# Sample rows of the second expert table fetched by indirect DMA, prompt rows multiplied in two stationary tiles

### What does this kernel compute?

```python
def block(xb):                                   # xb: tokens x 1024, after RMSNorm
    q = (xb @ w_q).reshape(-1, 8, 2, 128)        # 8 heads, two half queries
    s = einsum('thpc,pnc->thpn', q, sub_keys)    # 128 scores per half
    sv, si = top_k(s, 16)
    cand = sv[:, :, 0, :, None] + sv[:, :, 1, None, :]
    best, flat = top_k(cand.reshape(-1, 8, 256), 16)
    i1, i2 = ...                                 # the two keys of each of the 16
    idx = i1 * 128 + i2                          # expert number, 16384 experts
    gate = softmax(best)
    act = gelu(einsum('thkd,td->thk', u_tab[idx], xb))
    return einsum('thk,thkd->td', gate * act, v_tab[idx])
out = rmsnorm(x + peer(rmsnorm(x)))
```

### What was edited?

The prompt's 256 tokens keep the dense way; the 64 sample tokens keep it for the first table only.

*Second table.* For the sample, the 128 experts of a token are fetched. The sample's selection is packed so that partitions 0 to 63 hold heads 0 to 3 and partitions 64 to 127 heads 4 to 7 of the 64 tokens, 64 experts per partition. The hidden values of the sample (GELU of the first table, before gates) go to DRAM (`h_dram`), 64 DMAs by SP. GpSimd then fetches, per slot j of 64, one hidden value per partition (`hg`) and one row of v_tab per partition (`vg`, 128 x 4 KB, four buffers) by indirect DMA. VectorE multiplies gate and hidden value (`coef`) and adds coefficient times row to `sacc` (one operation of 128 x 1024 per slot), at fixed places between blocks 30 and 124 of its list. At the end four matmuls with parts of the identity add the two halves of the partitions.

*Prompt.* In the second table the coefficients (two tiles of 128 tokens) are stationary and v_tab's pieces of 512 columns move: 12 matmuls per block; the result lies by token, and the transposes are gone. VectorE makes all low halves there.

*First table.* Still 320 columns; pieces are 512 wide, raw tiles are whole blocks (512 KB). GpSimd makes all low halves from the third item of w_q on. Gates are made for 64 groups. The selection of the prompt starts while the queries still run. The three program blocks become one, all loops are written out, and 28 semaphores of the kernel's first block are cleared and used again.

```diff
-        NQ, NA = 16, 48
-        NG = NBLK - NA
+        NQ, NPT, NSM = 2 * PH, SEQ, NS * LS
+        HS = PH // 2
+        NA = 48
+        NG = NPT // 4
+        EXP_AT, RT_AT = 36, 41
+        V_GATHER = 28
+        group_at = {NA + g * (NBLK - NA) // NG: g for g in range(NG)}
...
+        def on_dve(u):
+            n, h = divmod(u, 2)
+            return n < 2 or n >= V0
...
+        J0 = V_GATHER + 2
+        j_at = {}
+        for j in range(NSM):
+            j_at.setdefault(J0 + j * (NBLK - 2 - J0) // NSM, []).append(j)
...
             @block.sync
...
+                def hidden_out(b):
+                    q = b // 2 % 2
+                    sp.wait_ge(gelu_done, b + 1)
+                    sp.dma_start(h_dram[:, b - 1:b + 1, :], hs[:, 2 * q:2 * q + 2]).then_inc(h_out[q], 16)
...
+                for n in range(NITEM):
+                    item(n)
...
+                    b = n - U0 - 5
+                    if 0 <= b < NBLK and b % 2:
+                        hidden_out(b)
...
             @block.gpsimd
...
+                pool.wait_ge(idx_ready, 2)
+                for q in range(2):
+                    pool.wait_ge(h_out[q], 16 * (NBLK // 4))
+                for j in range(NSM):
+                    pool.indirect_dma_start(hg[:, j:j + 1], None, h_flat,
+                                            bass.IndirectOffsetOnAxis(ap=hidx[:, j:j + 1], axis=0)) \
+                        .then_inc(hg_in[j // 16], 16)
+
+                def fetch(j):
+                    if j >= 4:
+                        pool.wait_ge(s_used, j - 3)
+                    pool.indirect_dma_start(vg[j % 4], None, v_rows,
+                                            bass.IndirectOffsetOnAxis(ap=eidx[:, j:j + 1], axis=0)) \
+                        .then_inc(vg_in[j % 4], 16)
...
             @block.tensor
...
+                for b in range(NBLK):
+                    n = V0 + b
+                    if b % 2 == 0:
+                        pe.wait_ge(c_lo, b // 2 + 1)
+                    s = b // 2 % 2
+                    for h in range(2):
+                        u = 2 * n + h
+                        pe.wait_ge(*LOW[u])
+                        for i in range(2):
+                            o = acc[:, 2 * i + h]
+                            cs = slice(P * i, P * i + P)
+                            pe.matmul(o, ch[s][:, b % 2, cs], wide(hi[u % 4]), start=b == 0, stop=False)
+                            pe.matmul(o, cl[s][:, b % 2, cs], wide(hi[u % 4]), start=False, stop=False)
+                            ins = pe.matmul(o, ch[s][:, b % 2, cs], wide(lo[u % 4]), start=False, stop=b == NBLK - 1)
+                        ins.then_inc(t_mm, 1)
...
             @block.vector
...
+                    dve.tensor_tensor(oh1[s], every, of(0), ALU.is_equal)
+                    link(dve.tensor_tensor(oh2[s], every, of(1), ALU.is_equal))
+                    dve.tensor_tensor(oh1[s], oh1[s], of(2), ALU.mult).then_inc(oh_ready, 1)
...
+                for b in range(NBLK):
+                    if b % 2 == 0:
+                        p = b // 2
+                        dve.wait_ge(c_hi, p + 1)
+                        dve.tensor_tensor(cl[p % 2], hid[:, b:b + 2], ch[p % 2], ALU.subtract).then_inc(c_lo, 1)
+                    for u in (2 * (V0 + b), 2 * (V0 + b) + 1):
+                        if on_dve(u):
+                            low(u)
+                    for j in j_at.get(b, ()):
+                        if j % 16 == 0:
+                            q = j // 16
+                            dve.wait_ge(hg_in[q], 256)
+                            link(dve.tensor_tensor(coef[:, j:j + 16], hg[:, j:j + 16], gate_s[:, j:j + 16], ALU.mult))
+                        dve.wait_ge(vg_in[j % 4], 16 * (j // 4 + 1))
...
+                            dve.scalar_tensor_tensor(out=sacc[:], in0=vg[j % 4], scalar=coef[:, j:j + 1], in1=sacc[:],
+                                                     op0=ALU.mult, op1=ALU.add).then_inc(s_used, 1)
```

More of the change, by code:

```diff
@@ new lines, in _ @@
+                pool.wait_ge(g_used, NG)
+                pool.wait_ge(h_used, NBLK - NA)
+                for j in range(4):
+                    fetch(j)
+                for b in range(V_GATHER, NBLK):
+                    for u in (2 * (V0 + b), 2 * (V0 + b) + 1):
+                        if not on_dve(u):
+                            pool.wait_ge(t_hi, u + 1)
+                            pool.tensor_tensor(wide(lo[u % 4]), raw[u // 2 % 4][:, u % 2], wide(hi[u % 4]),
+                                               ALU.subtract).then_inc(lo_pool, 1)
+                    for j in j_at.get(b, ()):
+                        if j + 4 < NSM:
+                            fetch(j + 4)
@@ L1887, in build_program @@
[L1887 to L1911 removed]
+                        scores(n - 2)
@@ L1926, in _ @@
+                pe.wait_ge(s_used, NSM)
+                pe.wait_ge(gelu_done, NBLK)
+                for h in range(2):
+                    for k in range(2):
+                        ins = pe.matmul(ph[0:NSM, h], ident[:, NSM * k:NSM * k + NSM], sacc[:, 512 * h:512 * h + 512],
+                                        start=k == 0, stop=k == 1)
+                ins.then_inc(fold_full, 1)
             @block.vector
@@ L1936, in _, with low @@
-                for i, (c0, w) in enumerate(PT):
-                    dve.wait_ge(rt14, i + 1)
+                def low(u):
+                    dve.wait_ge(t_hi, u + 1)
+                    dve.tensor_tensor(wide(lo[u % 4]), raw[u // 2 % 4][:, u % 2], wide(hi[u % 4]),
+                                      ALU.subtract).then_inc(lo_dve, 1)
+                for u in range(4):
+                    low(u)
+                link(dve.tensor_tensor(tmp_t, ident[:].rearrange("p (a t) -> p a t", a=2),
+                                       iota[:, 0:NSM].unsqueeze(1).to_broadcast([P, 2, NSM]), ALU.mult))
@@ new lines, in _, with top16 @@
+                dve.tensor_reduce(tcol[:], tmp_t.rearrange("p a t -> p (a t)"), AX, ALU.add)
+                link(dve.memset(best, 0.0))
+                def top16(values, index, source, groups):
+                    for half in range(2):
+                        e = slice(8 * half, 8 * half + 8)
+                        for g in groups:
+                            ins = dve.max(values(g)[:, e], source(g))
+                        link(ins)
+                        for g in groups:
+                            ins = dve.max_index(index(g)[:, e], values(g)[:, e], source(g))
+                        link(ins)
+                        if half == 0:
+                            for g in groups:
+                                ins = dve.match_replace(out=source(g), in_to_replace=values(g)[:, e], in_values=source(g),
+                                                        imm_value=NEG)
+                            link(ins)
```

723 lines of the change are left out of this document (312 added, 411 removed).

### Where does the old version spend its time?

One profiled execution on the slowest core, in us unless ns is written; L12 is line 12 of the kernel. 1 busy time (PEld: TensorE's weight loads), 2 busy tenths in 40 slices (PEclk: granted clock), 3 DMA queues, 4 the chain that ended last, 5 costly groups with the idle time before them and its releaser, 6 DMA issues. The chain is left out here.

```text
span 1599.1 us, 33294 instructions
## 1 busy us (share of the span) xinstructions
PE 1477.0 (92%) x10641; PEld 1364.3 (85%) x10641; DVE 1053.5 (66%) x2356; ACT 629.8 (39%) x1401; POOL 381.5 (24%) x411
## 2 busy tenths in 40 slices
PE   6999757988796998898999999999999999999997
PEld 5987525876346998898999999999999999999997
DVE  4566896434433389994799999999544444544544
ACT  4423052320104554455544444444444444444443
POOL 1200140010101068987544444444000000000000
PEclk9999778999798999998999999999999999999998
DMA  6430200000403343343333333333444444444444
GB/s 219 139 108 25 114 15 1 1 27 2 188 25 118 113 124 119 119 138 110 104 121 118 118 118 118 118 119 120 142 144 150 152 144 153 149 145 154 147 147 142
DMA packets 87828, 181.02 MB, mean 113 GB/s; under 512 B 10144, under 2 KB 10656, under 8 KB 86752
## 3 DMA queue, kind: packets, MB, share of 16 engines
q1 hardware_dynamic: 87776, 180.32, 34.6%
HBM read 174.05 MB, written 6.22 MB: 113 GB/s over the span
## 5 line engine op out<-in xcount | busy, mean ns | idle before, releaser
L1628 PE MATMUL ph<-xh,hi 128*128 128x320 f32 x1152 | 370.7, 322 | 26.6 <-POOL lo L1532 19.9
L1532 POOL TENSOR_TENSOR lo<-raw,hi 128x256 fp32r<-128x256 f32 x352 | 318.3, 911 | 310.8 <-ACT hi L1548 295.9
L1629 PE MATMUL ph<-xl,hi 128*128 128x320 f32 x1152 | 360.5, 313 | 0.0
L1630 PE MATMUL ph<-xh,lo 128*128 128x320 f32 x1152 | 360.1, 313 | 0.0
L1879 PE MATMUL acc<-xh,hi 128*128 128x320 f32 x1024 | 317.2, 310 | 3.2 <-DVE lo L1865 3.2
L1548 ACT ACTIVATE hi<-raw 128x256 fp32r<-128x256 f32 x576 | 229.9, 416 | 221.5 <-PE ph L1630 211.6
L1880 PE MATMUL acc<-xl,hi 128*128 128x320 f32 x1024 | 317.1, 310 | 0.0
L1881 PE MATMUL acc<-xh,lo 128*128 128x320 f32 x1024 | 317.1, 310 | 0.0
L1628 PEld LDWEIGHTS ph<-xh,hi 128*128 128x128 f32 x1152 | 220.7, 192 | 34.4 <-POOL lo L1532 24.8
L1629 PEld LDWEIGHTS ph<-xl,hi 128*128 128x128 f32 x1152 | 220.8, 192 | 0.0
L1630 PEld LDWEIGHTS ph<-xh,lo 128*128 128x128 f32 x1152 | 220.4, 191 | 0.0
(11 more groups left out here) (352 smaller groups left out, 1829.8 us busy)
## 6 DMA issues: line engine op xcount, KB each, us to landing
raw<-in_uT SPq DMA_DIRECT2D x256, 256.0 KB, 2.7
raw<-in_v SPq DMA_DIRECT2D x256, 256.0 KB, 2.8
wraw<-in_w_in SPq DMA_DIRECT2D x30, 512.0 KB, 3.5
raw<-in_w_q SPq DMA_DIRECT2D x32, 256.0 KB, 2.7
wo<-in_w_out SPq DMA_DIRECT2D x4, 1024.0 KB, 10.8
sth<-in_state_h SPq DMA_DIRECT2D x1, 2048.0 KB, 8.0
out_hgrn_s<-stn SPq DMA_DIRECT2D x1, 2048.0 KB, 7.0
zm<-in_x_rows SPq DMA_DIRECT2D x3, 512.0 KB, 5.0
```

Source lines behind the costliest of these rows:

```text
L1532: pool.tensor_tensor(wide(lo[u % 4]), raw[u // 2][:, u % 2], wide(hi[u % 4]), ALU.subtract).then_inc(lo_pool, 1)
L1628: pe.matmul(o, hi[s][:, k], xh[:, c], start=begin, stop=False)
L1629: pe.matmul(o, hi[s][:, k], xl[:, c], start=False, stop=False)
L1630: ins = pe.matmul(o, lo[s][:, k], xh[:, c], start=False, stop=end)
```

### What were the times without the change?

| | us |
|---|---|
| median of 3 runs | 1597.12 |
| lowest, highest | 1594.80, 1602.21 |
| span of the profiled execution (first to last instruction) | 1599.1 |
| TensorE busy in it | 1477.0 (92%) |
| VectorE, ScalarE, GpSimd busy | 1053.5, 629.8, 381.5 |

### What was expected?

TensorE was taken as the bound, with GpSimd late in ungated stretches. From the 1597.1 us median, -95.1 - 19.1 - 21 + 1.7 - 0.9 + 16.8 = -117.6 gives 1479.5, say 1480 us; range 1452 to 1550.

### What happened to the run time?

New time over old: 0.9395, so faster.

The changed kernel takes 1505.2 us (median of 4 runs, 1497.7 to 1508.4) against 1599.7 us before in the same session: a ratio of 0.9395, 95% interval 0.9358 to 0.9432. The forecast was 1480 us in a range of 1452 to 1550. The profiled execution has a span of 1495.7 us, against 1599.1 before, so the trace shows 103.4 us of the 117.6 that were forecast. The two medians lie only 94.4 us apart, since the profiled execution was the fastest of its four (1497.7 us): the trace can explain 14 us of what is missing, and the rest lies between executions and stays open.

The account below looks back on a forecast made before the run.

Parts of the forecast that it names:

- the first table ending near 1090 us: Sign that the prediction is right: the first table, ungated and gated parts, ends near 1090 us in the trace.
- The second table: Prompt only, TensorE bound: 1536 matmuls of 512 columns at 0.231 us replace 3072 of 320 columns; -95.1 us.
- The fetches: Indirect DMAs on GpSimd: VectorE, then TensorE, wait at block 30 of the second table for the first row; +16.8 us.
- g: GpSimd's time per fetch of a hidden value, second table: assumed 1.42 us, bounds 0.33 and 3.5; hidden under 1.16.
- the first rival: Second table: fetches are hidden, each under 1.16 us, so no gap at block 30; 1463 us, chance 0.20.
- The fourth: Second table: every fetch costs GpSimd several reads behind VectorE operations; about 1647 us at 4 us each, chance 0.11.
- The gated part: First table's blocks with gates: 64 groups of one-hot records instead of 80, 337.9 us instead of 357.0; -19.1 us.
- the second rival: First table: GpSimd, making all low halves, becomes the bound, gated blocks 5.0 us instead of 4.40; some 1525 us, chance 0.14.
- the third rival: Second table: VectorE becomes the bound through fetches' index reads, 9.1 against 8.3 us per three blocks; about 1506 us, chance 0.08.
- The ungated part: First table's blocks without gates: 172 us of work plus 12 of selection stalls, 184 instead of 205; -21 us.
- at nothing: Items forecast to cost nothing: clearing semaphores, the wider fill of ones, earlier residual load, straight-line code instead of loops.
- the seam: Between queries and first table: the 3.7 us VectorE to GpSimd hand-over, counted in the 205 us before, goes.

Follow-up runs that it names:

- the two runs with 348.0 us: Against the changed kernel: first fetched row met at block 40 instead of 30, 1487.2 us; or sample's fetches and accumulation left out, 1486.7 us.
- eight pieces: Changed kernel with VectorE's fill of ones as eight memsets of 2050 columns instead of one of 16400: 1484.3 us, 0.926.
- the 8-column memset: Changed kernel with the fill of ones as one memset of 16392 columns and one of 8 behind it: 1488.9 us, 0.9289.
- the 8-column multiplication: Changed kernel with the fill as memsets of 10768, 5624 and 8 columns, a two-operand multiplication of 8 columns between the first two: 1483.6 us, 0.9256.
- the wait: Changed kernel with the fill still one memset, but the first one-hot comparison waits for the fill's semaphore: 1483.2 us beside 1605.1.
- The last run: Changed kernel with short memset, earlier block-1 halves, first row at block 38, plus first selection burst in sixteen operations of 512 columns, not four of 2048: 1460.7 us.
- eight blocks later: Changed kernel with first fetched row at block 38 instead of 30, a short memset behind the fill and earlier block-1 high halves: 1467.1 us, 0.9166.

### Why was the prediction right, and where it was not?

*The number* is in the range, but at the upper edge of what the prediction gave to its own forecast (1468 to 1505), and it is nearer than its parts, because they missed in both directions: the second table with its gap came out 10.5 us better than forecast, the first table 26 us worse. The sign "the first table ending near 1090 us" did not come; it ended at 1114.7.

*The second table* carried the forecast, and its mechanism held: 1536 matmuls at 0.2257 us instead of 0.231, TensorE full. It gave 102 us instead of 95.

*The fetches* were the unknown, and the size was about right, in part by luck: 1.07 us was the geometric middle of two bounds taken from other operations, and the 0.35 added to it was for a wait behind VectorE, where the row has 0.30 us of "issue", in which the profile shows no wait. The fetch of a value takes GpSimd 1.05 us and 0.30 to the next one, 1.356 in all against 1.42 assumed (the line's own view, changed kernel):

```profile
L1596 POOL DMA_INDIRECT hg<-h_scratch,hidx x64: 940/1000/1469, 1122.1 to 1207.5; - x64
  issue: 19.2, 63
  DMA h_scratch<-late: 11.4, 1
```

The first starts 5.0 us after the second table, not 3. VectorE then waits 15.45 us for the first row, TensorE 12.91, since two low halves were made ahead. At g = 1.16 the gap would have vanished, and it wasn't under that; the first rival is out. The fourth (slow fetches) is out by the same row, and with it the estimate from the Trainium skill (GPSIMD Engine Reference, "Performance pitfalls for Q7 kernels"): by its figure a fetch would be some 10.9 us, the trace has 1.05.

*The gated part* has no idle of TensorE, so the second rival (GpSimd as the bound) is out. It took 343.1 us, not 337.9: the gated blocks lie 4.44 to 4.49 us apart, not 4.40, and four of them with an ungated one 21.46 instead of 21.11, sixteen times. What makes them longer, no run shows.

*VectorE as the bound of the second table*, the third rival, is out by the two runs with 348.0 us.

*The ungated part is the step that failed.* The work was right (170.5 us, 172 forecast), and so was the kind of its stalls: a full burst of four cost 5.4 us as forecast, and all stalls of the selection 14.1 (10.6 of idle, the rest the slower first matmuls behind each) where 12 were forecast (VectorE's step is 3.3 us, 3.1 forecast). The selection ended at 691 us, 690 forecast, with neither TensorE nor ScalarE waiting for it. What failed is a line under "at nothing": the wider fill of ones, because "VectorE has about 10 us before the first gate". I asked whether the engine that runs the fill has time for it, and it had; with a wait behind it the same width cost nothing. I didn't ask whom it holds up while it runs, nor what stands behind it now that the wait has moved. It cost 14.4 us of idle and 1.9 more of matmuls at the lower clock, 16.3; the four runs in which next to nothing is left of that hold (eight pieces, the 8-column memset, the 8-column multiplication, the wait) lie 16 to 22 us under the changed kernel, in other sessions and with intervals of some 6 us either way (the wait has one run and no interval). The remaining 4.4 us are block 1: the straight-line order puts ScalarE's wait for the last scores, which TensorE makes only after block 0, ahead of the high halves that TensorE needs next. Under the seam I counted a hand-over that goes (it went: block 0 follows the queries at once), and didn't follow ScalarE's queue. 170.5 + 14.1 + 16.3 + 4.4 = 205.3.

The Trainium skill (SBUF — State Buffer, "Who interferes with whom") has the rule behind the earlier trace rows, that a VectorE instruction with two SBUF inputs contends with a GpSimd instruction that reads SBUF. The last run bears it out by the width: steps of 3.3 us at 2048 columns, 1.57 at 512. The same section says that a VectorE instruction with at most one SBUF input, outside its two-port modes, doesn't contend with GpSimd. By that a memset is harmless, and wherever a piece stood ahead of another memset it was; with a reading operation free to start behind it, the trace has low halves of 17.87, 6.66, 5.06 and 3.21 us, and the measurement decides.

### What carries over to other kernels?

A step that is "free" because its engine has time must be asked two more questions: which other engine it keeps from its operands, and whether the next operation in the queue makes that worse. A wait that a change moves or drops belongs to the second: here it was the wait, not the width of the fill, that cost the time. Where GpSimd feeds the engine that sets the end, keep VectorE's operations narrow, and put a short one or a semaphore wait between a long memset and a reading operation. A fixed order that meets fetched data for the first time should meet it after the last fetch has landed: eight blocks later left no gap here.

### What did the runs show of the hardware that was not expected?

A GpSimd subtraction that begins while a memset runs on VectorE is held until the memset and the operation behind it are over, if that operation reads SBUF and is free to start. That was seen with a comparison of 512 columns, a copy of 512 and a multiplication of 64 behind it (low halves from 3.21 us beside 2050 columns to 17.87 beside 16400, instead of 1.3). With a multiplication of 8 columns, another memset, or a semaphore wait behind it the low halves took 1.30 us. The likely reason, which is argued and not shown, is that VectorE begins the reads of the next operation while the memset, which reads nothing, still writes, and that a read too long to be finished ahead keeps the access. Whether it is the width that frees the 8 columns, and where the bound then lies, whether every operation that reads does it, and whether an operation other than a memset can be overtaken so, stays open.

The record of a memset seems to begin late. The idle ahead of it grows with its length, 0.38 us for 2050 columns, 0.80 for 4100, 1.12 for 5632, 2.31 for 10768 and 3.48 for 16400, and in the changed kernel the held low half began at 736.12 and would have been over by 737.4, before the record's start at 738.60. Idle and record together make 17.2 us for 16400 columns.
